# The FFN's gated blocks are added to x by accumulating DMAs in SBUF instead of by VectorE

**Trace summary.** The page is one execution under the profiler, slowest core; times in us unless marked ns, Lnnn a source line. Parts: engine busy times, 40 slices in busy tenths (PEclk is TensorE's granted clock), DMA queues, the critical chain, the costliest instruction groups (busy, mean ns, idle before and its releaser), DMA issues.

```text
span 1753.6 us, 18033 instructions
## 1 busy us (share of the span) xinstructions
PE 1708.3 (97%) x7797; PEld 1393.9 (79%) x7797; DVE 797.3 (45%) x500; ACT 453.6 (26%) x412; POOL 25.8 (1%) x16
## 2 busy tenths in 40 slices
PE   4999999999999999999999999999999999999997
PEld 3767788777888888888888888888888888888886
DVE  5657897575443344334433443344334433443344
ACT  5441222442211221122122112211221122112214
POOL 0000000000000000000000000000000000000013
PEclk9999999999999999999999999999999999999999
DMA  8888999667333223322332233233223322332212
GB/s 353 315 331 337 374 351 366 218 238 278 109 96 96 96 97 96 96 96 96 96 96 96 96 96 96 96 98 97 92 97 104 98 92 100 104 98 93 99 48 96
DMA packets 93154, 264.11 MB, mean 151 GB/s; under 512 B 4112, under 2 KB 5440, under 8 KB 79680
## 3 DMA queue, kind: packets, MB, share of 16 engines
q1 hardware_dynamic: 92768, 262.50, 42.9%
q0 software_dynamic: 208, 1.07, 0.2%
q10 hardware_dynamic: 144, 0.07, 0.0%
HBM read 259.42 MB, written 4.19 MB: 150 GB/s over the span
## 4 chain that ended last, share of the span: by engine, by line
PE 94%; DMA 2%; DVE 2%; ACT 1%; issue 1%; SPq 0%; POOLq 0%; POOL 0%; DVEq 0%; ACTq 0%
PE banks L935 31%; PE banks L936 30%; PE banks L937 30%; PE banks L953 1%; DMA raw<-in_w_ffn_in 1%; DVE acc_a L639 1%; DMA xres<-in_x 1%; DMA raw<-in_w_ada 0%; PE banks L998 0%; ACT wsp L436 0%; PE banks L1039 0%; PE banks L969 0%; DVE xres L815 0%; DVE gated L809 0%; ACT xsp L415 0%
## 5 line engine op out<-in xcount | busy, mean ns | idle before, releaser
L732 DVE TENSOR_TENSOR wsp<-raw,wsp 128x2048 fp32r<-128x2048 f32 x144 | 331.6, 2303 | 715.4 <-ACT wsp L436 715.3
L436 ACT ACTIVATE wsp<-raw 128x2048 fp32r<-128x2048 f32 x144 | 276.0, 1916 | 972.3 <-PE banks L937 854.9
L935 PE MATMUL banks<-acts,wsp 128*128 128x512 f32 x1024 | 400.3, 391 | 2.4 <-DVE acts L863 2.4
L935 PE MATMUL banks<-wsp,hid 128*128 128x512 f32 x1024 | 398.5, 389 | 2.0 <-ACT gate L558 2.0
L937 PE MATMUL banks<-acts,wsp 128*128 128x512 f32 x1024 | 399.1, 390 | 0.0
L936 PE MATMUL banks<-acts,wsp 128*128 128x512 f32 x1024 | 398.9, 390 | 0.0
L936 PE MATMUL banks<-wsp,hid 128*128 128x512 f32 x1024 | 398.4, 389 | 0.0
L937 PE MATMUL banks<-wsp,hid 128*128 128x512 f32 x1024 | 398.3, 389 | 0.0
L935 PEld LDWEIGHTS banks<-acts,wsp 128*128 128x128 f32 x1024 | 192.7, 188 | 42.7 <-DVE acts L863 3.1
L935 PEld LDWEIGHTS banks<-wsp,hid 128*128 128x128 f32 x1024 | 192.3, 188 | 42.6 <-ACT gate L558 2.8
L937 PEld LDWEIGHTS banks<-acts,wsp 128*128 128x128 f32 x1024 | 192.5, 188 | 40.1
(11 more groups left out here) (130 smaller groups left out, 837.0 us busy)
## 6 DMA issues: line engine op xcount, KB each, us to landing
raw<-in_w_ada SPq DMA_DIRECT2D x96, 1024.0 KB, 7.1
raw<-in_w_ffn_in SPq DMA_DIRECT2D x64, 1024.0 KB, 5.3
raw<-in_w_ffn_out SPq DMA_DIRECT2D x64, 1024.0 KB, 5.0
raw<-in_w_mix SPq DMA_DIRECT2D x16, 1024.0 KB, 7.1
xres<-in_x SPq DMA_DIRECT2D x4, 1024.0 KB, 8.1
out<-xres SPq DMA_DIRECT2D x4, 1024.0 KB, 4.1
raw<-in_seq_table SPq DMA_DIRECT2D x1, 1024.0 KB, 13.5
gfin<-in_g_final POOLq DMA_DIRECT2D x1, 1024.0 KB, 4.9
```

The lines of the kernel that those rows point to most:

```text
L436: nc.scalar.activation(wsp[:, ws, 0, :, :], raw[:, slot, :].rearrange("p (a n) -> p a n", a=UK), ACT.Copy).then_inc(w_hi, 1)
L732: nc.vector.tensor_tensor(wsp[:, ws, 1, :, :], raw[:, slot, :].rearrange("p (a n) -> p a n", a=UK), wsp[:, ws, 0, :, :].bitcast(F32), ALU. ...
L935: nc.tensor.matmul(bank, w_hi_ap, m_hi, start=first, stop=False)
```

**Starting point.**

| item | value |
|---|---|
| device time, median of 3 | 1753.34 us (1750.55 to 1753.36) |
| profiled execution: page span | 1753.6 us |
| profiled execution: first to last instruction of core 0 | 1751.8 us, mean granted TensorE clock 0.996 |
| PE (TensorE matmuls) | 1708.3 us busy, 97% |
| DVE (VectorE) | 797.3 us, 45% |
| ACT (ScalarE) | 453.6 us, 26% |
| POOL (GpSimd) | 25.8 us, 1% |
| DMA | 264.11 MB, mean 151 GB/s; about 96 GB/s in the FFN stage |
| chain that ended last | PE 94%, DMA 2%, DVE 2%, ACT 1% |

**Reference program.**

```python
def _rmsnorm(x, g, eps=1e-6):
    return x * lax.rsqrt(jnp.mean(x * x, axis=-1, keepdims=True) + eps) * g

def _modulate(x, g, shift, scale):
    return _rmsnorm(x, g) * (1 + scale) + shift

def _sq_relu_mlp(h, w_in, w_out):
    return jnp.square(jax.nn.relu(h @ w_in)) @ w_out

# x: 512 tokens x 2048, fp32; w_in 2048 x 8192, w_out 8192 x 2048
mod_x = silu(c) @ w_ada + b_ada
sh1, sc1, ga1, sh2, sc2, ga2 = jnp.split(mod_x, 6, axis=-1)
hx = _modulate(x, g_norm_mix, sh1, sc1)
x = x + ga1 * fourier_mix(hx, fno_w_out)          # real part of a 2-D FFT, then a 2048 x 2048 product
x = x + ga2 * _sq_relu_mlp(_modulate(x, g_norm_ffn, sh2, sc2), w_ffn_in, w_ffn_out)
return _rmsnorm(x, g_final)
```

**Change tried.** For the 31 FFN blocks ahead of the last one, VectorE only multiplies by the gate into `gated`. GpSimd waits for that (`y_read`) and issues two DMAs for each block, each of two token tiles (128 partitions x 2 x 512 fp32), that read `gated` and accumulate into `xres`. A new semaphore, `x_added`, rises by 16 for each DMA; the next block's multiply, the next chunk's first ReLU, the final squares, the final multiply on GpSimd and the update of the last block wait for it. GpSimd's three final multiplies by `g_final` follow all of its DMAs in its program. The first product's adds and the last block's tile-by-tile adds stay on VectorE.

```diff
--- before.py
+++ after.py
@@ -243,7 +243,7 @@
         gate_ready = sem("gate_ready")
         w_hi, w_lo, w_used = sem("w_hi"), sem("w_lo"), sem("w_used")
         y_read = sem("y_read")
-        x_updated = sem("x_updated")
+        x_updated, x_added = sem("x_updated"), sem("x_added")
         tile_sum = sem("tile_sum")
         tile_gated = sem("tile_gated")
         tile_updated = sem("tile_updated")
@@ -327,14 +327,28 @@
                 pool.wait_ge(acc_zero, i + 1)
                 pool.dma_start(acc_a[0:1, :], bias_rows[i:i + 1, :]).then_inc(brow_in, 16)
 
+            def add_block(chunk, d):
+
+                cols = slice(COLS * d, COLS * (d + 1))
+                pool.wait_ge(y_read, DB * chunk + Y1 + d + 1)
+                for t in range(0, TT, 2):
+                    pool.dma_start(xres[:, t:t + 2, cols], gated[:, t:t + 2, :], accum_op=ALU.add).then_inc(x_added, 16)
+
+            for d in range(DB):
+                add_block(0, d)
             pool.wait_ge(col_sum, 4)
             pool.dma_start(gfin[:, :], g_final.to_broadcast([P, D])).then_inc(gfin_in, 16)
+            for chunk in range(1, CHUNKS - 1):
+                for d in range(DB):
+                    add_block(chunk, d)
+            for d in range(DB - 1):
+                add_block(CHUNKS - 1, d)
 
 
             pool.wait_ge(gfin_in, 16)
             for d in range(DB - 1):
                 cols = slice(COLS * d, COLS * (d + 1))
-                pool.wait_ge(x_updated, Y1 + DB * (CHUNKS - 1) + d + 1)
+                pool.wait_ge(x_added, 32 * (DB * (CHUNKS - 1) + d + 1))
                 nc.gpsimd.tensor_tensor(gained[:, :, cols], xres[:, :, cols],
                                         gfin[:, cols].unsqueeze(1).to_broadcast([P, TT, COLS]),
                                         ALU.mult).then_inc(gain_done, 1)
@@ -343,7 +357,7 @@
                 if t < TT - 1:
                     pool.wait_ge(tile_updated, TT + t)
                 else:
-                    pool.wait_ge(x_updated, Y1 + DB * CHUNKS)
+                    pool.wait_ge(x_updated, Y1 + 1)
                 nc.gpsimd.tensor_tensor(gained[:, t, cols], xres[:, t, cols], gfin[:, cols], ALU.mult)\
                     .then_inc(gain_done, 1)
 
@@ -473,7 +487,7 @@
             def block_squares(stage, d, y, tiles=range(TT)):
 
                 if d < DB - 1:
-                    act.wait_ge(x_updated, y)
+                    act.wait_ge(x_updated if stage == 1 else x_added, y)
                 for t in tiles:
                     if d == DB - 1 and t < TT - 1:
                         act.wait_ge(tile_updated, (TT - 1) * (stage - 1) + t + 1)
@@ -534,7 +548,10 @@
                 h = HALVES * chunk + 2 * g + half
                 act.wait_ge(w_used, CU * chunk + (MU + UP_END[g]))
                 if half == 0 and g == 0:
-                    act.wait_ge(x_updated, Y1 + DB * chunk)
+                    if isinstance(chunk, int) and chunk == 0:
+                        act.wait_ge(x_updated, Y1)
+                    else:
+                        act.wait_ge(x_added, 32 * DB * chunk)
                 if half == 0:
                     act.wait_ge(h2_lo, DT)
                 if not isinstance(h, int) or h >= 1:
@@ -569,7 +586,7 @@
             with act.Fori(1, CHUNKS) as chunk:
                 chunk_body(chunk)
             for d in range(DB - 1):
-                block_squares(2, d, Y1 + DB * (CHUNKS - 1) + d + 1)
+                block_squares(2, d, 32 * (DB * (CHUNKS - 1) + d + 1))
 
             def scale_tile(t):
 
@@ -580,7 +597,7 @@
 
 
             for t in range(TT):
-                block_squares(2, DB - 1, Y1 + DB * CHUNKS, [t])
+                block_squares(2, DB - 1, Y1 + 1, [t])
                 act.wait_ge(mean_done, 3 + t)
                 nc.scalar.activation(rms[:, 2, t:t + 1], mean[:, 2, t:t + 1], ACT.Sqrt).then_inc(rms_done, 1)
                 scale_tile(t)
@@ -783,15 +800,18 @@
 
                 dve.wait_ge(w_used, done)
                 dve.wait_ge(gate_ready, gates)
-                if not isinstance(y, int) or y >= 1:
+                if isinstance(y, int) and 1 <= y <= Y1:
                     dve.wait_ge(x_updated, y)
+                elif not isinstance(y, int) or y > Y1:
+                    dve.wait_ge(x_added, 32 * y - 32 * Y1)
                 cols = slice(COLS * d, COLS * (d + 1))
                 nc.vector.tensor_tensor(gated[:, :, :], banks[:, b:b + 4, :] if source is None else source,
                                         gate[:, cols].unsqueeze(1).to_broadcast([P, TT, COLS]),
                                         ALU.mult).then_inc(y_read, 1)
-                dve.wait_ge(y_read, y + 1)
-                nc.vector.tensor_tensor(xres[:, :, cols], xres[:, :, cols], gated[:, :, :],
-                                        ALU.add).then_inc(x_updated, 1)
+                if isinstance(y, int) and y < Y1:
+                    dve.wait_ge(y_read, y + 1)
+                    nc.vector.tensor_tensor(xres[:, :, cols], xres[:, :, cols], gated[:, :, :],
+                                            ALU.add).then_inc(x_updated, 1)
 
             def update_tiles(i, y, gates, done, after=None):
 
@@ -799,7 +819,10 @@
                 before = (TT - 1) * CHUNKS * i
                 cols = slice(COLS * d, COLS * (d + 1))
                 dve.wait_ge(gate_ready, gates)
-                dve.wait_ge(x_updated, y)
+                if i == 0:
+                    dve.wait_ge(x_updated, y)
+                else:
+                    dve.wait_ge(x_added, 32 * (y - Y1))
                 for t in range(TT):
                     last = t == TT - 1
                     if last:
```

**Forecast.** The prediction took TensorE to bound the FFN stage (PE 97% busy), counted 0 for the adds taken off VectorE, no loop stall and +6.6 us at the end, about +6.5 us in sum: 1760 us, range 1754 to 1774.

**Outcome.** Run time went up by 0.85%.

| | before | after |
|---|---|---|
| device time, median | 1752.3 us | 1768.36 us (1765.43 to 1769.81) |
| ratio, 95% interval | | 1.0085 [1.007, 1.0101] |
| profiled execution, first to last instruction | 1751.8 us | 1765.1 us |
| TensorE's last matmul ends | 1741.3 us | 1743.1 us |
| from there to the last instruction | 10.5 us | 22.0 us |

The account below looks back on a forecast made before the run.

Parts of the forecast that it names:

- No gain from the adds taken off VectorE, counted as 0: FFN stage: taking 31 adds, some 71 us, off VectorE gains 0, as it idles there waiting for ScalarE's weight halves.
- No stall of TensorE in the chunks, with 7 to 12 us from a gated block to the end of its add: FFN loop: adds end 7 to 12 us after gating; closest blocks come about 10 us apart, with further slack, so no stall.
- The tail grows because GpSimd's program puts three multiplies behind its last DMA issue: Kernel's end: three g_final multiplies follow block 2's DMA issue, running from about 1728 to 1742; last gain near 1750, +6.6 us.
- the rival named to the other side: Kernel's end: multiplies run faster on idle VectorE, issue is short, the tail absorbs them, time stays at 1753; same 17%.
- 1 to 2 us of issue: Kernel's end: issuing block 2's DMAs takes GpSimd 1 to 2 us after gating, so multiplies start about 1728.
- VectorE's tile updates only queued behind late multiplies: Kernel's end: VectorE's updates, ready from 1736.9 for the second tile, queue behind late gains; last gain near 1750, not 1743.4.

**Why the prediction was right in direction and short in size.**

The kernel became slower by a ratio of 1.0085 [1.007, 1.0101], about 15 us, because the tail got longer: from TensorE's last matmul to the end it took 22.0 us instead of 10.5. The main cause is the last chunk's block 2, whose accumulating DMAs, and with them GpSimd's three multiplies by `g_final`, come late, the multiplies in one pile behind the DMAs. With only block 2's adds put back on VectorE, and 23 of the 31 blocks still added by DMAs, the kernel took 1753.08 us, a ratio of 0.9989 [0.9977, 1.0001] to the kernel before, and the last multiply again came 2.55 us after the last matmul starts. The forecast of 1760 us had the direction and the place, but its sum of +6.5 us is less than half of what was measured; the time lies in the range of 1754 to 1774 us because the range was wide.

- **No gain from the adds taken off VectorE, counted as 0: right.** VectorE's busy time fell by 63 us, and TensorE's waits at the FFN's two products were 3.9 us after and 4.4 us before.
- **No stall of TensorE in the chunks, with 7 to 12 us from a gated block to the end of its add: right, the second in part by luck.** The add of the last block 2 landed 10.7 us after the block was gated, but not because the transfer was slow: 5.7 us went by until the second DMA was issued, and it landed 5.0 us later. VectorE waited for the adds 23.3 us in all, and TensorE never behind it. The DMA engines' share in the FFN rose from about 0.30 to 0.44, and the median landing of the "up" weights from 5.3 to 5.8 us, without a wait.
- **The tail grows because GpSimd's program puts three multiplies behind its last DMA issue: right in mechanism.** Two of the multiplies moved ahead of those DMAs gave 4.0 us back (1762.4 us, ratio 1.004). The three multiplies took 14.1 us, close to the forecast 3 x 4.62; that they would run faster beside an idle VectorE, the rival named to the other side, is not seen.
- **"1 to 2 us of issue" ahead of the multiplies: the term that was most mis-sized.** Issue took from 1728.2 to 1734.3, 6.1 us. Each DMA takes 1.2 us, but the second of the pair stood for 4.1 us, until 0.3 us after the landing of the first. The forecast had the multiplies start 12.9 us ahead of the start of the last matmul (1740.87 - 1728); they started 8.4 us ahead of it (1742.73 - 1734.34). That is 4.5 of the 5.9 us by which the last multiply came later than forecast (14.99 us behind the start of the last matmul instead of 1750 - 1740.87 = 9.1). With twice the memory for descriptors this gap was gone at the end, and the kernel took 1763.8 us (ratio 1.0043); the tail was shorter by 4.0 us.
- **VectorE's tile updates only queued behind late multiplies: missed a hold, worth about 1 us.** The forecast let VectorE update the first two tiles while GpSimd multiplied. In the trace it waited for the DMA add (the first tile's update started 4.14 us ahead of the last matmul instead of 7.64) and then stood in that tile's add, 9.67 us instead of 0.69, until GpSimd's three multiplies were done. From their end to the start of the last multiply it took 9.3 us, where the forecast had 8 (1742 to 1750). Without the hold, as told below, it took 8.2 us.

That hold is shown: with the product of the tile in PSUM, so that VectorE's add read one operand from SBUF, the add took 0.69 us during the same multiplies, against 9.67 us with both operands in SBUF. But removing the hold alone left the kernel at 1766.7 us, 1.0062 [1.0042, 1.0082], with a tail only 1.1 us shorter, because VectorE then waited 5.29 us for GpSimd's multiply of tile 0. The hold is how the pile shows in the trace; the pile and the late landing are what cost the time.

The runs don't split the loss into shares that add up: the earlier multiplies and the larger descriptor memory each gave 4.0 us, and both together were not tried. Only the removal of block 2's DMA add gave back all 12.4 us. That the tail is all of the loss in these runs is seen from its length: against before it was 1.0 us shorter with block 2 back on VectorE, 7.5 us longer with the two multiplies moved, 7.5 us with the larger descriptor memory and 10.4 us with the product in PSUM, each within 0.06% of the time that the ratio gives. For the change itself it was 11.5 us longer, 0.66% against the 0.85% measured. Of the rest, 1.6 us in the profiled execution are a fall of the granted clock near 440 us, which the run with block 2 back on VectorE shows too; the remainder stays open.

**What to carry to other kernels.**

Work moved off an idle engine's slack gains nothing where TensorE never waited for it (here 63 us of VectorE's, with TensorE's waits at 3.9 us against 4.4); ask instead what it delays at the end, where the same block is needed at once. Where an engine issues DMAs in program order and waits to issue them, as GpSimd did here for 4.1 us, its later work stands behind that wait, so its compute for blocks that are ready belongs ahead of the wait for the last block (4.0 us here), or the last block stays off that path (12.4 us here). Where GpSimd computes from SBUF during a tail, look whether VectorE's instructions with two SBUF operands stand beside it: here an add took 9.67 us instead of 0.69, and a weight split 3.56 us instead of 2.29.

**What the hardware showed that was not expected.**

- A VectorE add with two SBUF operands that began at 1739.32 us, during the second of GpSimd's three back-to-back multiplies, ended at 1749.0, after the third (1748.4): 9.67 us for 0.69 us of work. It did not get in between two multiplies, which in the trace left no gap: they started 4.6 us apart and lasted about 5.1 us each.
- The second of two 512 KB accumulating DMAs of GpSimd started 5.3 us after the first in the last pair, with `dynamic_dma_scratch_size=1024`; with 2048 the last pair was issued within 2.45 us.
- A DMA add of 512 KB within SBUF landed 5.3 us after its issue in the median of 62 (5.0 to 9.7 us), as long as a weight load of 1 MB in the FFN took (medians of 5.0 and 5.8 us).
